# PEER output stage: sample sums read in pieces in other PSUM banks, even last rows scaled by gate on arrival, last product and output in parts

**Trace summary.** The page is one execution under the profiler, slowest core; times in us unless marked ns, Lnnn a source line. Parts: engine busy times, 40 slices in busy tenths (PEclk is TensorE's granted clock), DMA queues, the critical chain, the costliest instruction groups (busy, mean ns, idle before and its releaser), DMA issues.

```text
span 2831.4 us, 36954 instructions
## 1 busy us (share of the span) xinstructions
PE 2383.7 (84%) x13736; PEld 1675.7 (59%) x13736; DVE 1742.4 (62%) x3163; ACT 654.6 (23%) x911; POOL 854.2 (30%) x804
## 2 busy tenths in 40 slices
PE   6899999999999999989797777777777777777775
PEld 2499999999999999979742322222222322222222
DVE  2258768768789554547755555555675755555545
ACT  1142333333333453436420111111101101111011
POOL 3212110110110000000454445454344545455442
PEclk9899999999999999999999999999999999999998
DMA  9977775785774655545899999999999999999996
GB/s 305 329 260 268 241 274 197 235 285 185 245 254 138 198 179 178 176 128 185 337 422 422 422 422 421 421 422 422 422 422 418 393 422 422 422 422 422 422 422 285
DMA packets 210206, 910.30 MB, mean 321 GB/s; under 512 B 18918, under 2 KB 18918, under 8 KB 134950
## 3 DMA queue, kind: packets, MB, share of 16 engines
q0 software_dynamic: 112448, 713.35, 62.2%
q1 hardware_dynamic: 97611, 194.98, 21.4%
HBM read 902.09 MB, written 7.86 MB: 321 GB/s over the span
## 4 chain that ended last, share of the span: by engine, by line
PE 48%; DMA 35%; DVE 9%; issue 5%; POOL 1%; ACT 1%; POOLq 0%; DVEq 0%; SPq 0%; ACTq 0%
DMA vRing<-in_peer_v,idxV 22%; PE ps L610 12%; PE ps L614 12%; PE ps L612 12%; DMA uRow<-in_peer_u,idxU 9%; PE ps L859 7%; DMA modRing<-in_w_mod 2%; PE ps L635 2%; DVE uRow L1770 2%; DVE acc L1402 1%; DVE wL L1325 1%; PE ps L585 1%; DMA raw<-in_w_q 1%; DMA uRow<-in_peer_v,idxV 1%; POOL vRing L482 1%
## 5 line engine op out<-in xcount | busy, mean ns | idle before, releaser
L859 PE MATMUL ps<-vRing,diag 128*128 128x512 f32 x2176 | 1009.3, 608 | 348.5 <-DMA vRing<-in_peer_v,idxV 324.8
L859 PEld LDWEIGHTS ps<-vRing,diag 128*128 128x128 f32 x2176 | 397.3, 192 | 955.8 <-issue 842.7
L610 PE MATMUL ps<-actH,wH 128*128 128x288 f32 x2816 | 846.7, 301 | 21.2 <-DVE actL L1297 18.0
L612 PE MATMUL ps<-actL,wH 128*128 128x288 f32 x2816 | 834.6, 296 | 0.0
L614 PE MATMUL ps<-actH,wL 128*128 128x288 f32 x2816 | 831.8, 295 | 0.0
L1325 DVE TENSOR_TENSOR wL<-raw,wH 128x1024 fp32r<-128x1024 f32 x352 | 428.7, 1223 | 347.4 <-ACT wH L906 345.7
L610 PEld LDWEIGHTS ps<-actH,wH 128*128 128x128 f32 x2816 | 530.8, 188 | 48.0 <-issue 32.7
L906 ACT ACTIVATE wH<-raw 128x1024 fp32r<-128x1024 f32 x352 | 372.4, 1060 | 719.9 <-PE ps L614 637.7
L614 PEld LDWEIGHTS ps<-actH,wL 128*128 128x128 f32 x2816 | 533.3, 189 | 0.0
L612 PEld LDWEIGHTS ps<-actL,wH 128*128 128x128 f32 x2816 | 531.7, 189 | 0.1
L482 POOL DMA_INDIRECT vRing<-in_peer_v,idxV x272 | 326.8, 1202 | 481.5 <-PE ps L859 438.6
(11 more groups left out here) (231 smaller groups left out, 1087.2 us busy)
## 6 DMA issues: line engine op xcount, KB each, us to landing
raw<-in_w_in SPq DMA_DIRECT2D x224, 512.0 KB, 4.2
restRing<-in_w_mod POOLq DMA_DIRECT2D x128, 512.0 KB, 6.9
modRing<-in_w_mod POOLq DMA_DIRECT2D x64, 512.0 KB, 8.4
raw<-in_w_b_out SPq DMA_DIRECT2D x32, 512.0 KB, 3.7
raw<-in_w_a_out SPq DMA_DIRECT2D x32, 512.0 KB, 4.1
raw<-in_w_o SPq DMA_DIRECT2D x32, 512.0 KB, 3.8
raw<-in_w_q SPq DMA_DIRECT2D x32, 512.0 KB, 4.4
uRow<-in_peer_u,idxU POOLq DMA_INDIRECT x288, 16.3
```

Source lines behind the costliest of these rows:

```text
L610: nc.tensor.matmul(out, wh, actH[:, kc, :], start=(kc == 0), stop=False, skip_group_check=True)
L612: nc.tensor.matmul(out, wh, actL[:, kc, :], start=False, stop=False, skip_group_check=True)
L859: mm = nc.tensor.matmul(ps[:, 4 + n, :], diag[:, k, :], vRing[:, k % 4, n * 512:(n + 1) * 512], start=(first and k == 0), stop=True, skip_ ...
```

**Starting point.**

| what | value |
|---|---|
| median of 3 runs | 2836.15 us (2835.03 to 2840.38) |
| profiled execution, its own time | 2833.33 us |
| its span in the trace | 2831.4 us |
| granted TensorE clock over the span | 0.982 |
| busy share PE / VectorE / ScalarE / GpSimd | 84% / 62% / 23% / 30% |

**Reference program.**

```python
def _peer(u, w_q, sub_keys, peer_u, peer_v):     # u: 256 prompt + 32 sample tokens, D = 2048
    ...                                          # per token and head: 16 of 16384 experts, eid and softmax g
    act = jax.nn.gelu(jnp.einsum('td,tkd->tk', ub, peer_u[eid]), approximate=False)
    return jnp.einsum('tk,tkd->td', g * act, peer_v[eid])   # 8 heads x 16 experts per token

# in _layer:
    f = _peer(u2.reshape(N * L, D_MODEL), w_q, sub_keys, peer_u, peer_v).reshape(N, L, D_MODEL)
    x = _layernorm(ALPHA * x + (1 + g2) * f, ln2_g, ln2_b)
```

**Change tried.** Five things. (1) The last tile's sums go to banks 0 to 3 instead of 4 to 7, so its product no longer waits for the samples' sums to be read; the copy, the `fold` product and the read of the samples become pieces laid among the dots of step 11 (copy after dot 0, fold ahead of TensorE's row 3, read after dot 3, the five finishing pieces after dots 4, 5, 6, 7 and 13). (2) The last 16 v gathers take the u slots first (gated by dots 13 to 15) and then the v slots. (3) Each even row of the last step is multiplied by weight and gate as it comes and then added, with the residual added at row 0: two operations a row where one stood before, and none of the three gate and residual operations at the end. (4) The last odd row's product signals each bank, and the sum is read from PSUM in four parts. (5) The last normalisation and the last output go in two halves.

```diff
         def last_row(k):
             n = k % LAST_RING
-            if n < 4:
-                return vRing[:, n, :], v_in[n], 16 * (4 * (STEPS - 1) + k // LAST_RING + 1)
-            return uRing[n - 3][:, :], u_in[n - 3], 16 * (4 * STEPS + OVER[n - 3] + k // LAST_RING + 1)
+            if n >= 3:
+                return vRing[:, n - 3, :], v_in[n - 3], 16 * (4 * (STEPS - 1) + k // LAST_RING + 1)
+            return uRing[n + 1][:, :], u_in[n + 1], 16 * (4 * STEPS + OVER[n + 1] + k // LAST_RING + 1)
...
-            for t in range(3):
+            for t in range(2):
...
+            for h in range(2):
+                sp.wait_ge(y_ready, 3 + h)
+                sp.dma_start(y_prompt[P:2 * P, h * D // 2:(h + 1) * D // 2], fin[:, h * D // 2:(h + 1) * D // 2])
...
-                if k < 4:
-                    pool.wait_ge(v_done, TOPK * (STEPS - 1) + k - 3)
+                if k < 3:
+                    pool.wait_ge(dot_done, TOPK * (STEPS - 1) + 14 + k)
                 elif k < LAST_RING:
-                    pool.wait_ge(dot_done, TOPK * (STEPS - 1) + 10 + k)
+                    pool.wait_ge(v_done, TOPK * (STEPS - 1) + k - 6)
...
+                bank = 4 if t < 2 else 0
+                if t == 1:
+                    pe.wait_ge(f_free, 1)
+                if t == 2:
+                    pe.wait_ge(dot_done, TOPK * a)
+                add_experts(a, True, bank, beside=(t == 0), fold_at=3 if t == 2 else None)
...
+            def copy_samples():
+                dve.wait_ge(v_done, TOPK * (TILES[SAMPLES][1] + 1))
+                dve.wait_ge(y_out, 16)
+                V.tensor_copy(fin[:, :], ps[:, 4:8, :].rearrange("p b n -> p (b n)")).then_inc(fs_ready, 1)
+            def take_samples():
+                dve.wait_ge(folded, 1)
+                V.tensor_tensor(fin[0:TS, :], ps[0:TS, 4:8, :].rearrange("p b n -> p (b n)"), g2S[:, :], ALU.mult)
...
+            def take_last():
+                dve.wait_ge(v_done, TOPK * STEPS - TOPK // 2 - 1)
+                dve.wait_ge(y_out, 32)
+                for n in range(4):
+                    dve.wait_ge(last_bank, n + 1)
+                    V.tensor_tensor(fin[:, n * 512:(n + 1) * 512], ps[:, n, :], g2P[:, n * 512:(n + 1) * 512],
+                                    ALU.mult).then_inc(f_free, 1)
...
+                    for o, w in [(0, D // 2), (D // 2, D // 2)] if t == 2 else [(0, D)]:
+                        V.scalar_tensor_tensor(out=fin[0:m, o:o + w], in0=fin[0:m, o:o + w], scalar=ve[0:m, 2:3],
+                                               in1=lnB[0:m, o:o + w], op0=ALU.mult, op1=ALU.add).then_inc(y_ready, 1)
...
+                    pieces = dict(zip((0, 3, 4, 5, 6, 7, 13), [copy_samples, take_samples] + finish(SAMPLES)))
...
             for k in range(0, TOPK, 2):
                 slot, landed, count = last_row(k)
-                if k == TOPK - 2:
-                    dve.wait_ge(v_mixed, k // 2)
-                    chain.link(V.tensor_tensor(mixed[:, :], mixed[:, :], g2P[:, :], ALU.mult))
-                    chain.all()
-                    chain.link(V.tensor_tensor(mixed[:, :], mixed[:, :], x1Tok[2][:, :], ALU.add))
                 dve.wait_ge(landed, count)
-                if k == 0:
-                    V.tensor_scalar(mixed[:, :], slot, wts[:, 1, 0:1], None, ALU.mult).then_inc(v_mixed, 1)
-                elif k < TOPK - 2:
-                    dve.wait_ge(v_mixed, k // 2)
-                    V.scalar_tensor_tensor(out=mixed[:, :], in0=slot, scalar=wts[:, 1, k:k + 1],
-                                           in1=mixed[:, :], op0=ALU.mult, op1=ALU.add).then_inc(v_mixed, 1)
-                else:
-                    chain.link(V.scalar_tensor_tensor(out=slot, in0=slot, scalar=wts[:, 1, k:k + 1],
-                                                      in1=g2P[:, :], op0=ALU.mult, op1=ALU.mult))
-                    chain.all()
-                    chain.link(V.tensor_tensor(mixed[:, :], mixed[:, :], slot, ALU.add))
-            take_sum(2)
+                chain.link(V.scalar_tensor_tensor(out=mixed[:, :] if k == 0 else slot, in0=slot,
+                                                  scalar=wts[:, 1, k:k + 1], in1=g2P[:, :],
+                                                  op0=ALU.mult, op1=ALU.mult))
+                chain.all()
+                at_least(dve, v_mixed, k // 2)
+                V.tensor_tensor(mixed[:, :], mixed[:, :], x1Tok[2][:, :] if k == 0 else slot, ALU.add)\
+                 .then_inc(v_mixed, 1)
+            take_last()
```

More of the change, by code:

```diff
@@ L298, in hybrid_step @@
         v_mixed = sem("v_mixed")
+        last_bank = sem("last_bank")
         f_free = sem("f_free")
@@ L395, in _ @@
             sp.dma_start(lnB[:, :], ln2_b.broadcast_to((P, D))).then_inc(ln_in, 16)
-            for t in range(3):
+            for t in range(2):
                 sp.wait_ge(y_ready, t + 1)
-                dst = y_sample if t == SAMPLES else y_prompt[t // 2 * P:(t // 2 + 1) * P, :]
+                dst = y_sample if t == SAMPLES else y_prompt[0:P, :]
                 sp.dma_start(dst, fin[0:ROWS[t], :]).then_inc(y_out, 16)
-            sp.wait_ge(y_out, 48)
+            for h in range(2):
+                sp.wait_ge(y_ready, 3 + h)
+                sp.dma_start(y_prompt[P:2 * P, h * D // 2:(h + 1) * D // 2], fin[:, h * D // 2:(h + 1) * D // 2])\
+                  .then_inc(y_out, 16)
+            sp.wait_ge(y_out, 64)
         @block.gpsimd
@@ L847, in _, with add_experts @@
             SIDE_AT = {1: 0, 4: 1, 7: 2, 10: 3, 12: 4}
-            def add_experts(s, first, beside=False):
+            def add_experts(s, first, bank=4, beside=False, fold_at=None):
                 for k in range(TOPK):
@@ L853, in add_experts @@
                         side_job(SIDE_AT[k])
+                    if fold_at == k:
+                        fold_samples()
                     if beside and k == 14:
@@ L858, in add_experts, with fold_samples @@
                     for n in range(4):
-                        mm = nc.tensor.matmul(ps[:, 4 + n, :], diag[:, k, :], vRing[:, k % 4, n * 512:(n + 1) * 512],
+                        mm = nc.tensor.matmul(ps[:, bank + n, :], diag[:, k, :], vRing[:, k % 4, n * 512:(n + 1) * 512],
                                               start=(first and k == 0), stop=True, skip_group_check=True)
                     mm.then_inc(v_done, 1)
-            for t, (a, b) in enumerate(TILES):
[L864 to L873, removed]
+            def fold_samples():
+                pe.wait_ge(fs_ready, 1)
+                for n in range(4):
+                    mm = nc.tensor.matmul(ps[0:TS, 4 + n, :], fold[:, :], fin[:, n * 512:(n + 1) * 512],
+                                          start=True, stop=True)
+                mm.then_inc(folded, 1)
+            for t, (a, b) in enumerate(TILES):
+                bank = 4 if t < 2 else 0
[4 more added lines that the diff above has]
+                add_experts(a, True, bank, beside=(t == 0), fold_at=3 if t == 2 else None)
                 if b - a > 1:
                     with pe.Fori(a + 1, b) as s:
-                        add_experts(s, False)
+                        add_experts(s, False, bank)
                 if t < 2:
@@ L883, in _ @@
                 for n in range(4):
-                    mm = nc.tensor.matmul(ps[:, 4 + n, :], diag[:, k, :], slot[:, n * 512:(n + 1) * 512],
+                    mm = nc.tensor.matmul(ps[:, n, :], diag[:, k, :], slot[:, n * 512:(n + 1) * 512],
                                           start=False, stop=True, skip_group_check=True)
-                mm.then_inc(v_done, 1)
+                    if k == TOPK - 1:
+                        mm.then_inc(last_bank, 1)
+                if k < TOPK - 1:
+                    mm.then_inc(v_done, 1)
         @block.scalar
@@ L1761, in weigh, with step @@
                 at_least_apart(dve, idxv_ready, s + 1)
-            def step(t, s, par_, more=True, pieces=()):
+            def step(t, s, par_, more=True, pieces={}):
                 chain.restart()
@@ L1775, in step @@
                         V.tensor_copy(idxV[:, par_, :], idxU[:, par_, :]).then_inc(idxv_ready, 1)
-                    if k < len(pieces):
+                    if k in pieces:
                         pieces[k]()
@@ L1780, in step, with take_first @@
                 weigh(s, par_)
[L1782 to L1792, removed]
+            def take_first():
+                dve.wait_ge(v_done, TOPK * (TILES[0][1] + 1))
+                V.tensor_tensor(fin[:, :], ps[:, 4:8, :].rearrange("p b n -> p (b n)"), g2P[:, :], ALU.mult)\
+                 .then_inc(f_free, 1)
+                dve.wait_ge(f_free, 1)
+            def copy_samples():
[4 more added lines that the diff above has]
+                dve.wait_ge(folded, 1)
+                V.tensor_tensor(fin[0:TS, :], ps[0:TS, 4:8, :].rearrange("p b n -> p (b n)"), g2S[:, :], ALU.mult)\
+                 .then_inc(f_free, 1)
+                dve.wait_ge(f_free, 2)
+            def take_last():
```

(46 more changed lines are left out.)

**Outcome.** The kernel needs nearly the same time, 0.19% less.

The changed kernel takes 2834.13 us (median of 22 runs, 2826.26 to 2837.90), beside 2837.73 us for the kernel before (22 runs of the same comparison). The ratio is 0.9981, with a 95% interval of 0.9974 to 0.9988: faster by 5.4 us (3.4 to 7.4), where 9.4 us were forecast. The two medians themselves lie 3.6 us apart, within that interval.

The account below looks back on a forecast made before the run. Gathers were taken to set the pace at 422 GB/s, one 1 MB block every 2.49 us. Terms of -4.8, -2.0, -1.6 and -1.0 us gave 2836.15 - 9.4 = 2826.8, predicted as 2827 us, range 2822.5 to 2831.5.

Parts of the forecast that it names:

- A pause in the gathers is paid in full at the end: Start of last tile: gathers at 271 and 372 GB/s against 422; new banks and pieces remove nearly all, -4.8 us.
- The u slots first bring the last landing forward, -2.0 us: Start of last rows: fourth to seventh gathers come about 3 us forward, last landing perhaps only in part, -2.0 us.
- Quarter reads follow the banks, -1.6 us: Behind the last block: PSUM reads follow the banks and end some 0.9 us behind the product, -1.6 us.
- Half the output leaves early, -1.0 us: Kernel's end: half the output leaves about 1.2 us early, shortening the 4.2 us from issue to span's end, -1.0 us.
- Against it, VectorE may stretch GpSimd's issues of gathers: Last rows: nearly unbroken VectorE work delays gathers; with the samples' whole pause kept, about 2839 us; no chance of its own.

Follow-up runs that it names:

- other kernel with the old code: Kernel before plus only the last rows' part (slot order, gated even rows, quarter reads, halves), samples' sums read as before: 2835.00 us beside 2838.24, ratio 0.9991.

**Why the prediction was wrong in one term and near in the others.**

The main cause of the measured 5.4 us (3.4 to 7.4) is the end of the kernel. With the last rows' part alone in the kernel before (new slot order, gated even rows, the sum read in quarters, the output in halves), the trace shows 38.6 us from the last dots to the last product and 17.9 us from there to the end, where the kernel before has 40.3 and 20.6: 4.4 us less. These stretches repeat: all five traces of kernels with the whole of this part have 38.6 to 38.7 and 17.9, both traces without any of it have 40.0 to 40.3 and 20.6. The samples' part (their sums read in pieces, the last tile in other banks) brings 1.2 us in the comparison of the two traces. Timed alone, the last rows' part has a ratio of 0.9991 (0.9982 to 1.0) and the samples' part 1.0002 (0.9993 to 1.001), together 2 us of gain. These intervals are too wide to prove the split; it rests on the marks in the traces.

The time itself was forecast as 2827 us and came out as 2834.13. Of these 7.1 us, 1.6 lie in the start value, taken from 3 runs (2836.15 us) where 22 runs gave 2837.73; most of the rest is the term that follows.

**"A pause in the gathers is paid in full at the end": this step failed.** The forecast took the fall from 422 to 271 and 372 GB/s at the last tile's start as 4.8 us lost and won back whole. The pause did go (420 and 424 GB/s now), but from the end of step 10, where the last tile starts, to the end of step 17, the last with dots, the time fell only from 562.7 to 561.5 us. Another kernel with the old code in that stretch took 564.1, so by the marks the term is 1.2 to 2.6 us instead of 4.8. The timing of the samples' part alone allows at most 2.0.

It was not eaten by the new pieces. With the samples' copy, fold, read and normalisation left out altogether, the stretch took 561.35 us against the changed kernel's 561.47.

It was the price of the pause that was wrong. In the changed kernel a pause was made in step 16 by idle work on VectorE. With 4.6 us of work the transfers lost 4.9 us by their bytes (381 GB/s for 50 us against 422), and the dots came 1.9 us late; with 6.9 us of work they lost 6.2 us, and the dots came 4.1 us late. So 3.0 and 2.1 us of the two pauses were free. These are single traces, and no rule for the free part comes out of two lengths.

The same shows from the other side in the mean rates of the real change. The kernel before lost 4.9 us by its bytes in step 11 and then moved 422 GB/s in all of steps 12 to 17. The changed kernel lost 1.1 us in step 11 but moved only 420 GB/s behind it, some 2.3 us lost over 481 us (give or take 0.6, as the rates are whole numbers). In step 11, for example, it fell to 395 and 403 GB/s from 2270 to 2290 us, right behind the choosing of experts, where the kernel before, with its pause 30 us earlier, moved 420 (2260 to 2280 us). Together the changed kernel's losses of 3.4 us nearly make up what is missing from the 4.8. The other kernel with the old code had 396 and 421 GB/s, 5.1 and 1.1 us lost, 2.8 us more than the changed kernel, and its stretch was 2.6 us longer. The kernel without the samples' work moved 420 GB/s in steps 12 to 17, so the new pieces are not the cause of these dips.

Why a pause is partly free, and why the dips behind it are missing where one was made, stays open. A possible reason, not shown for single DMA engines since the trace does not name them: the GB/s are a sum over 16 DMA engines, while a block counts as landed only when all have done their share. Engines that ran ahead would lose bytes in a pause but delay nobody. It does not explain all: in the shallow dip at 2270 to 2290 us the DMA share stood at 1.00 and 1.01, so by the trace the engines were busy there. That a gather's semaphore is complete only with all 16 engines' increments is what the Trainium skill says, in DMA: Bandwidth & Descriptors, section Why a DMA increments its semaphore by 16 and not by 1; no record here shows the single increments against the engines.

Step by step, part of the won time is seen to go in the next two steps: steps 12 and 13 together took 161.0 us before and 162.3 in the changed kernel (161.9 in the other kernel with the old code). Both kernels load a piece of program code in step 12. DMA queues between 2310 and 2330 us, first the kernel before, then the changed one (the kind "instruction" is the code; below, the median from issue to landing):

```profile
q14 instruction: 1, 0.01, 0.1%
...
vRing<-in_peer_v,idxV POOLq DMA_INDIRECT x5, 15.3
uRow<-in_peer_u,idxU POOLq DMA_INDIRECT x4, 16.4
```

```profile
q14 instruction: 1, 0.01, 0.1%
...
vRing<-in_peer_v,idxV POOLq DMA_INDIRECT x4, 16.3
uRow<-in_peer_u,idxU POOLq DMA_INDIRECT x4, 17.3
```

At the one packet the gathers of the changed kernel land 1.0 us later from issue, those of the kernel before do not; it had paused 90 us earlier. In step 16, far from any pause, such a packet comes again, and there the gathers of both kernels land 1.0 us later (16.3 us for v, 17.4 for u) and both need 80.4 to 80.5 us instead of 79.5. On the changed kernel's timeline it is the one gap between dots of 5.9 us instead of 4.97:

```profile
2317.87 2.29 DVE L1784 SCALAR_TENSOR_TENSOR uRow<-uRow,u2Last 128x2048 f32<-128x2048 f32 x1 [2.67 <-DMA uRow<-in_peer_u,idxU]
...
2323.79 2.29 DVE L1784 SCALAR_TENSOR_TENSOR uRow<-uRow,u2Last 128x2048 f32<-128x2048 f32 x1 [3.62 <-DMA uRow<-in_peer_u,idxU]
```

In the other kernel with the old code the same gap was 5.5 us. The link between packet and gap is their coincidence; no run took the packet away.

**"The u slots first bring the last landing forward, -2.0 us": nearly right in size.** From the last dots to the last product's start it was 40.3 us and is 38.7, so -1.6. The net hides two larger terms. With the old order put back in the changed kernel it took 41.6 us: with the new even rows the order brings 2.9 us, and with the old order the doubled work on the even rows costs 1.3.

**"Quarter reads follow the banks, -1.6 us": right in size.** The sum's read ended 6.3 us behind the last product's start and now ends 4.5 behind it, -1.7. The four reads do not wait for the banks one by one, though: VectorE is busy with the last even row until 2817.27 us, the product has run since 2815.13, and the reads then follow without a gap, 2.48 us in all. The end of that row's addition sets their start.

**"Half the output leaves early, -1.0 us": right.** The span ended 4.3 us behind the last normalisation and now ends 3.2 behind it, -1.1.

**"Against it, VectorE may stretch GpSimd's issues of gathers": the mechanism was right, and its place in the sum was missed.** It was named as the way to the slower side and given no term. Behind the start of the two-operand operations on VectorE most issues take 1.9 to 2.9 us instead of 0.94. With the old order three blocks are issued ahead of that work, with the new one five; in the 10 us behind the last dot the gathers then move some 338 GB/s instead of 225. That the slower issues are hidden by this head start is a reading of these rows; no run changed the head start alone.

**What to carry to other kernels.**

A dip in the mean transfer rate was an upper bound of its price in all the cases here: 4.8 us of lost bytes were worth 1.2 to 2.6, 4.9 were worth 1.9, and 6.2 were worth 4.1. Price a dip by the arrival of the waiting work against the steady period (step 11 before took 82.6 us, a steady step 79.5), not by the missing bytes, and ask what the stretches behind it will lose once it is gone. Before building an elaborate hiding of some work, leave the work out once; here that would have shown at once that at most 1 to 3 us were to be had. Behind the last transfer every microsecond counted in full, and those two terms were forecast from the timeline to within 0.1 us.

**What the runs showed of the hardware.**

- Gathers issued by GpSimd took 0.94 us to issue on a free VectorE and 2.0 to 2.9 us beside VectorE operations with two operands in SBUF (2774.06 to 2779.61 with the old slot order). The Trainium skill, SBUF — State Buffer, section SBUF: two separate sides, says that such an operation takes the port pair shared with GpSimd for the whole instruction, but only against a GpSimd operation that reads SBUF. The gathers take their row numbers from `idxV` in SBUF, and the issues that end just behind VectorE's operations agree; the one that began 0.01 us behind such an operation and took 0.94 us (2779.10) does not, and no run shows that it is this read which waits.
- In the changed kernel VectorE leaves the dots for 9.3 us a step to choose experts (2500.87 to 2510.17 in step 14), and the gathers in flight cover it: the step took 79.5 us (2457.58 to 2537.06), the 32 blocks at 2.49 us. Another 4.6 us ahead of it in step 16 cost 1.9 us, another 6.9 us cost 4.1.
- The end of step 0, ahead of which all kernels have the same code, lay anywhere between 1408.0 and 1415.2 us in the traces. Such scatter is larger than the whole effect here, and only marks inside the trace told the parts apart.
- Within the steps, the traces repeat far better: the four kernels with the last tile in the new banks and no added pause took 561.3 to 561.6 us from the end of step 10 to that of step 17.
